# Grouping the 512-column matmuls ahead of the 256-column ones in the joined up and down projections

## The chip, the cores and the metric

The kernel runs on one NeuronCore of a Trainium2 chip. The metric is the device time of one execution in microseconds; the time shown is the median of repeated executions. Beside it stands one profiled execution, from which every duration in this text is read.

## The reference

Three transformer-like layers are applied to x, of shape (1, 256, 1024), in float32. Layers 0 and 1 are a mixer (retention or differential attention, with memory attention beside it) and a SwiGLU feed-forward block; layer 2 is a Mamba-2 and forgetting-attention mixer with a convolution-gated feed-forward block. What the change touches is the feed-forward part:

```
h = rms_norm(x, ffn_norm_w[layer]);  gu = h @ w_gate_up[layer]          # 1024 -> 5632: "up"
x = x + (silu(gu[..., :2816]) * gu[..., 2816:]) @ w_down[layer]         # 2816 -> 1024: "down"
# layer 2: h @ w_up, causal_depthwise_conv, silu(gate) * val, @ w_down
```

The tolerance wants more than one reduced-precision product gives, so every weight and every activation is held as a high part and a low part (high + low = the float32 value), and a product is high x high + high x low + low x high.

## The kernel before

Data are kept feature-major: a tile of an activation is 128 features by T = 256 tokens. The high and low parts of activation tile t lie side by side in `xw_parts` (the normed stream) or `act_parts` (the feed-forward's inner activation), so that 512 consecutive columns hold both. Weights arrive by DMA from SyncE's queue in a ring of four slots of 128 x 1024 (`ring_raw`); ScalarE copies the high part (L1225, `ring_hi`) and VectorE subtracts it to get the low part (L1735, `ring_lo`), three tiles ahead of TensorE. TensorE walks over one weight tile after another in `project` (L775); it waits for the tile's low part (`lo_done`) and for a free PSUM bank (`out_ready`), then runs over the tile's 128 x 128 blocks (8, or 6 in the third part of a down output). `last.then_inc(tile_done)` tells ScalarE and VectorE that the output can be read.

There are two ways to form a block's product. The ordinary one is three matmuls of 256 columns: high weights x high activation, high weights x low activation, low weights x high activation (L771, L772, L773). The joined one is used where `ph.halves(i, c)` holds: one matmul of 512 columns with the high weights over both activation parts into all 512 columns of the PSUM bank, and one of 256 columns with the low weights into the first 256 columns. VectorE and ScalarE add the two halves of the bank afterwards (`copy_low` and `swiglu_evac` in up, L1820 in down). Blocks with odd k run the low-weight matmul first (L766, L767), blocks with even k the 512-column one first (L769, L773), so the order in a tile is

```
H0 L0 | L1 H1 | H2 L2 | L3 H3 | ...      H = 512 columns, L = 256 columns
```

`halves` holds in up0 and up1 (44 tiles of 8 blocks each) and, in down0, down1 and down2, for seven of the eight outputs (each output is three tiles of 8, 8 and 6 blocks, all into one bank); the eighth output of down, up2 and all other projections use the ordinary three matmuls. The first tile of up and the first output of down also wait, block by block, for the activation (`ready(t)`). Every matmul has its own weight load (LDWEIGHTS), which the program issues ahead of it.

Of the kernel before, what the change touches and what calls it, by code (L numbers as in the profile page):

```python
# [23 lines left out]
P = 128  # L24
T = 256
DM = 1024
# [317 lines left out]
def program(nc, x_in, mem_in, params_in, consts_in, w, out):  # L344
# [9 lines left out]
    with ExitStack() as ctx:  # L354
# [3 lines left out]
        def sem(name):  # L358
            return ctx.enter_context(nc.semaphore(name))
# [5 lines left out]
        ring_hi, ring_lo = ring_parts[:, 0:RING * DM], ring_parts[:, RING * DM:2 * RING * DM]  # L365
# [25 lines left out]
        bank = [ctx.enter_context(nc.psum_tensor(f"bank{b}", [P, 512], f32)) for b in range(2)]  # L391
# [41 lines left out]
        tile_done = sem("tile_done")  # L433
# [50 lines left out]
        def tile(buf, k, width=T):  # L484
            return buf[:, ds(k * T, width)]
# [7 lines left out]
        def high(parts, k):  # L493

            return parts[:, ds(k * (2 * T), T)]
# [77 lines left out]
        for layer in range(3):  # L573
            for steps in PLAN[layer]:
                for kind, *key in steps:
                    k = (layer, *key)
# [28 lines left out]
        def norm_bank(n):  # L605

            first = min(number["norm", k] for _, k in number if type(k[0]) is str and k[1] == 1 and _ == "norm")
            count_ = sum(1 for _, k in number if type(k[0]) is str and k[1] == 1 and _ == "norm")
            return bank[7 if 0 <= n - first < count_ and (n - first) % 2 else 4]
# [81 lines left out]
        def _(sp):  # L691
# [44 lines left out]
            for name, n, _, _ in PHASES:  # L736
                ph = PH[name]
                body = 12 if ph.per == 3 else 4
                start = 2 if name == "kv" else 0
                if n // body - start > 1:  # L740
                    with sp.Fori(start, n // body) as i:
                        for c in range(body):
                            load(ph, i, c, body)
                elif n // body > start:
                    for c in range(body):
                        load(ph, start, c, body)
                for c in range(n // body * body, n):
                    load(ph, 0, c, n)
# [8 lines left out]
        def _(pe):  # L757
            mm = nc.tensor.matmul

            def products(ps, a, parts, t, start, stop, halves=False, low_first=False):  # L760

                w_hi, w_lo = ring_hi[:, a:a + P], ring_lo[:, a:a + P]
                if halves and low_first:
                    mm(ps[:, 0:T], w_lo, high(parts, t), start=False, stop=False)  # L766
                    return mm(ps[:, 0:2 * T], w_hi, tile(parts, 2 * t, 2 * T), start=False, stop=stop)  # L767
                if halves:
                    mm(ps[:, 0:2 * T], w_hi, tile(parts, 2 * t, 2 * T), start=start, stop=False)  # L769
                else:  # L770
                    mm(ps[:, 0:T], w_hi, high(parts, t), start=start, stop=False)  # L771
                    mm(ps[:, 0:T], w_hi, low(parts, t), start=False, stop=False)  # L772
                return mm(ps[:, 0:T], w_lo, high(parts, t), start=False, stop=stop)  # L773

            def project(ph, i, c, parts, ready, halfway=None):  # L775

                slot, g = ph.tile(i, c)
                n = ph.out(i, c)
                b = ph.bank(i, c)
                part = c % ph.per  # L780
                first = type(i) is int and i == 0
                pe.wait_ge(lo_done, g + 1)
                if part == 0 and c - 1 not in ph.wide:
                    freed = ph.freed(i, c)
                    if not (type(freed) is int and freed <= 0):
                        pe.wait_ge(out_ready, freed)
                last = None
                if ph.by_token(c):
                    second = c not in ph.wide
                    for k in range(4):  # L790
                        if halfway and k == 2:
                            halfway(c)
                        t = ph.inputs[4 * second + k]
                        a = slot * DM + k * T
                        w_hi, w_lo = ring_hi[:, a:a + T], ring_lo[:, a:a + T]
                        for tt in range(2):
                            o = bank[b][:, tt * T:(tt + 1) * T]
                            x_hi, x_lo = (m(parts, t)[:, tt * P:(tt + 1) * P] for m in (high, low))
                            mm(o, x_hi, w_hi, start=not second and k == 0 and tt == 0, stop=False)  # L799
                            mm(o, x_hi, w_lo, start=False, stop=False)  # L800
                            last = mm(o, x_lo, w_hi, start=False, stop=second and k == 3 and tt == 1)  # L801
                    last.then_inc(tile_done, 1)
                    return
                for k in range(ph.blocks[part]):
                    if halfway and k == ph.blocks[part] // 2:
                        halfway(c)
                    kk = part * 8 + k
                    t = ph.inputs[kk]
                    if first and c < ph.per:
                        ready(t)  # L810
                    a = slot * DM + k * P
                    end = part == ph.per - 1 and k == ph.blocks[part] - 1
                    last = products(bank[b], a, parts, t, kk == 0, end, ph.halves(i, c), k % 2 == 1)
                last.then_inc(tile_done, 1)

            def project_first_two(ph, parts, ready):

                for part in range(2):
                    for c in range(2):
                        pe.wait_ge(lo_done if part else first_lo, c + 1)  # L820
                        b = bank[ph.bank(0, c)]
                        for t in range(4 * part, 4 * part + 4):
                            if c == 0:
                                ready(t)
                            last = products(b, c * DM + t * P, parts, t, t == 0, t == KT - 1)
                        if part:
                            last.then_inc(tile_done, 1)
# [46 lines left out]
            def run(name, parts, ready, q=None, then=None, halfway=None):  # L874
                ph = PH[name]
                if name == "kv":
                    project_first_two(ph, parts, ready)
                for c in range(ph.body):
                    if name != "kv" or c >= 2:
                        project(ph, 0, c, parts, ready, halfway)  # L880
                    if name[:2] in ("kv", "in") and c == (3 if name == "kv" else 2):
                        root_by_token(q)
                    if c == (2 if name == "kv" else 0) and q is not None:
                        mean_square(q)
                    if then:
                        then(c)
                if name == "kv":
                    for c in range(ph.body):
                        project(ph, 1, c, parts, ready)
                elif ph.turns > 1:  # L890
                    with pe.Fori(1, ph.turns) as i:
                        for c in range(ph.body):
                            project(ph, i, c, parts, ready)
# [1463 lines left out]
```

## Time and profile before

| | us |
|---|---|
| median of 3 runs (1041.34 to 1041.59) | 1041.55 |
| the profiled execution | 1041.01 |
| its span, first to last instruction | 1039.2 |
| TensorE matmul busy, 7372 matmuls | 1025.1 (99%) |
| TensorE weight load busy, 7372 loads | 942.4 (91%) |
| VectorE busy | 796.5 (77%) |
| ScalarE busy | 635.4 (61%) |

Matmuls are pipelined: the duration shown for one (0.28 us for 256 columns) includes time in which the next one already runs, so the pace of TensorE is read from the distance between the starts of two matmuls and not from the durations. A granted clock of 1.00 is the 2.4 GHz level and 0.50 is the 1.2 GHz level.

### The profile page before, as it was taken

The page shows a single profiled execution, that of the slowest core. Times are in us where ns is not written, and L with a number is a line of the kernel's source. Part 1 is how long each engine was busy: PE and PEld are TensorE (multiplying, and loading weights), DVE is VectorE, ACT ScalarE, POOL GpSimd, SP SyncE. Part 2 cuts the span into 40 slices and gives each one's busy share as a digit, 9 for nine tenths or more (in the row PEclk, how much of TensorE's full clock was granted, in tenths as well). Part 3 has the DMA queues.
Part 4 walks back from the last instruction along what each step waited for, and adds up shares of the span by engine and source line. Part 5 has one row for each costly group of instructions (what it writes and reads, how often), then busy time and mean ns, then how long its engine had stood idle before and what let it go on. Part 6 is the DMA issues. An engine that isn't in the chain of part 4 may idle for free.

```text
span 1039.2 us, 21815 instructions
## 1 busy us (share of the span) xinstructions
PE 1025.1 (99%) x7372; PEld 942.4 (91%) x7372; DVE 796.5 (77%) x1301; ACT 635.4 (61%) x1188; POOL 236.8 (23%) x204
## 2 busy tenths in 40 slices
PE   8999999999999999999999999999999999999998
PEld 7989988888889898888888899999898999999988
DVE  6875897877665988988777569978968579999853
ACT  7754775665554667766666456766666666666532
POOL 3200044444110000244443110000201034444300
PEclk9999999999999999999999999999999999999999
DMA  8543465655665332655666654543333355555563
GB/s 299 184 140 94 129 224 192 186 191 179 199 187 184 122 103 71 212 189 184 194 186 186 200 186 155 166 159 123 112 132 122 131 165 193 182 182 182 179 204 104
DMA packets 52483, 174.36 MB, mean 168 GB/s; under 512 B 5952, under 2 KB 7232, under 8 KB 52288
## 3 DMA queue, kind: packets, MB, share of 16 engines
q1 hardware_dynamic: 52416, 173.46, 52.1%
q8 instruction: 43, 0.70, 0.3%
q14 instruction: 24, 0.20, 0.1%
HBM read 172.39 MB, written 1.05 MB: 167 GB/s over the span
## 4 chain that ended last, share of the span: by engine, by line
PE 55%; DVE 5%; ACT 2%; issue 1%; DMA 0%; DVEq 0%; SPq 0%; ACTq 0%
PE bank L773 7%; PE bank L771 6%; PE bank L772 6%; PE scores L773 4%; PE scores L769 4%; PE scores L767 4%; PE bank L767 3%; PE bank L769 3%; PE scores L772 2%; PE scores L771 2%; PE scores L766 2%; PE bank L766 2%; PE bank L799 2%; PE bank L800 2%; PE bank L801 2%; DVE ring_parts L1735 1%
## 5 line engine op out<-in xcount | busy, mean ns | idle before, releaser
L1735 DVE TENSOR_TENSOR ring_parts<-ring_raw,ring_parts 128x1024 fp32r<-128x1024 f32 (+2 forms) x343 | 421.4, 1232 | 34.6 <-ACT ring_parts L1225 28.9
L1225 ACT ACTIVATE ring_parts<-ring_raw 128x1024 fp32r<-128x1024 f32 (+2 forms) x343 | 341.5, 999 | 63.2 <-PE scores L767 28.1
L773 PE MATMUL bank<-xw_parts,ring_parts 128*128 128x256 f32 x648 | 182.2, 281 | 0.0
L771 PE MATMUL bank<-xw_parts,ring_parts 128*128 128x256 f32 x472 | 136.6, 289 | 0.3 <-DVE con L1880 0.2
L772 PE MATMUL bank<-xw_parts,ring_parts 128*128 128x256 f32 x472 | 133.4, 283 | 0.0
L773 PEld LDWEIGHTS bank<-xw_parts,ring_parts 128*128 128x128 f32 x648 | 123.4, 190 | 7.5
L799 PE MATMUL bank<-ring_parts,xw_parts 128*128 128x256 f32 x384 | 112.9, 294 | 0.2 <-DVE u L1923 0.2
L800 PE MATMUL bank<-ring_parts,xw_parts 128*128 128x256 f32 x384 | 108.5, 283 | 0.0
L801 PE MATMUL bank<-ring_parts,xw_parts 128*128 128x256 f32 x384 | 108.4, 282 | 0.0
L773 PE MATMUL bank<-act_parts,ring_parts 128*128 128x256 f32 x381 | 107.8, 283 | 0.0
L1655 POOL TENSOR_TENSOR act_parts<-tmp,act_parts 128x256 f32 (+1 forms) x66 | 61.7, 935 | 166.3 <-ACT act_parts L1301 166.3
L773 PE MATMUL scores<-xw_parts,ring_parts 128*128 128x256 f32 x352 | 98.6, 280 | 0.0
L771 PEld LDWEIGHTS bank<-xw_parts,ring_parts 128*128 128x128 f32 x472 | 90.3, 191 | 2.4 <-issue 1.5
L772 PEld LDWEIGHTS bank<-xw_parts,ring_parts 128*128 128x128 f32 x472 | 90.4, 192 | 0.1
L771 PE MATMUL bank<-act_parts,ring_parts 128*128 128x256 f32 x282 | 82.0, 291 | 1.8 <-DVE act_parts L1741 1.5
L772 PE MATMUL bank<-act_parts,ring_parts 128*128 128x256 f32 x282 | 80.4, 285 | 0.0
L799 PEld LDWEIGHTS bank<-ring_parts,xw_parts 128*128 128x128 f32 x384 | 73.2, 191 | 5.6 <-issue 5.4
L773 PEld LDWEIGHTS bank<-act_parts,ring_parts 128*128 128x128 f32 x381 | 73.2, 192 | 4.2
L1663 POOL TENSOR_TENSOR tmp<-tmp,rstd 128x256 f32<-128x256 f32 x44 | 74.2, 1686 | 9.4 <-ACT tmp L1306 9.3
L1651 POOL TENSOR_TENSOR scratch<-scratch 128x256 f32<-128x256 f32 x47 | 46.8, 995 | 120.1 <-ACT scratch L1236 118.7
L773 PEld LDWEIGHTS scores<-xw_parts,ring_parts 128*128 128x128 f32 x352 | 66.9, 190 | 7.5
L800 PEld LDWEIGHTS bank<-ring_parts,xw_parts 128*128 128x128 f32 x384 | 73.4, 191 | 0.1
(273 smaller groups left out, 2555.0 us busy)
## 6 DMA issues: line engine op xcount, KB each, us to landing
ring_raw<-w_up SPq DMA_DIRECT2D x132, 512.0 KB, 3.6
ring_raw<-w_in SPq DMA_DIRECT2D x85, 512.0 KB, 3.6
ring_raw<-w_down SPq DMA_DIRECT2D x48, 512.0 KB, 3.5
ring_raw<-w_down SPq DMA_DIRECT2D x24, 384.0 KB, 4.0
ring_raw<-w_oa SPq DMA_DIRECT2D x16, 256.0 KB, 2.6
ring_raw<-w_ob SPq DMA_DIRECT2D x16, 256.0 KB, 2.9
ring_raw<-w_oa SPq DMA_DIRECT2D x8, 512.0 KB, 3.6
ring_raw<-w_ob SPq DMA_DIRECT2D x8, 512.0 KB, 3.6
```

Of the source, the lines that this page charges most:

```text
L767: return mm(ps[:, 0:2 * T], w_hi, tile(parts, 2 * t, 2 * T), start=False, stop=stop)
L769: mm(ps[:, 0:2 * T], w_hi, tile(parts, 2 * t, 2 * T), start=start, stop=False)
L771: mm(ps[:, 0:T], w_hi, high(parts, t), start=start, stop=False)
L772: mm(ps[:, 0:T], w_hi, low(parts, t), start=False, stop=False)
L773: return mm(ps[:, 0:T], w_lo, high(parts, t), start=False, stop=stop)
L799: mm(o, x_hi, w_hi, start=not second and k == 0 and tt == 0, stop=False)
L800: mm(o, x_hi, w_lo, start=False, stop=False)
L801: last = mm(o, x_lo, w_hi, start=False, stop=second and k == 3 and tt == 1)
L1225: A(ring_hi[:, slot * DM:slot * DM + width], ring_raw[:, slot * DM:slot * DM + width], ACT.Copy).then_inc(hi_done, 1)
L1655: G.tensor_tensor(low(act_parts, f), two(prod, h), high(act_parts, f).bitcast(f32), SUB).then_inc(ffn_lo, 1)
L1663: G.tensor_tensor(two(gate_s, h), two(gate_s, h), rstd[:, :], MUL).then_inc(silu_scaled, 1)
L1735: V.tensor_tensor(ring_lo[:, a:b], ring_raw[:, a:b], ring_hi[:, a:b].bitcast(f32), SUB).then_inc(lo_done, 1)
```

## The change

Where `halves` holds, except for the first tile of an up phase and the first output (three tiles) of a down phase, `project` now calls a new function `grouped`. It takes the tile's blocks in groups of four (a six-block tile gives a group of four and one of two) and issues the 512-column matmuls of the group one after the other, then its 256-column ones. Operands, matmul count, PSUM bank and semaphores stay; the last matmul of a tile is now a 256-column one, where before it was a 512-column one.

```diff
+                if ph.halves(i, c) and not (first and c < ph.per):
+                    grouped(ph, bank[b], parts, slot, part).then_inc(tile_done, 1)
+                    return
                 for k in range(ph.blocks[part]):
...
+            def grouped(ph, ps, parts, slot, part):
+
+                n = ph.blocks[part]
+                for k0 in range(0, n, 4):
+                    group = range(k0, min(k0 + 4, n))
+                    for k in group:
+                        a, t = slot * DM + k * P, ph.inputs[part * 8 + k]
+                        mm(ps[:, 0:2 * T], ring_hi[:, a:a + P], tile(parts, 2 * t, 2 * T),
+                           start=part == 0 and k == 0, stop=False)
+                    for k in group:
+                        a, t = slot * DM + k * P, ph.inputs[part * 8 + k]
+                        last = mm(ps[:, 0:T], ring_lo[:, a:a + P], high(parts, t),
+                                  start=False, stop=part == ph.per - 1 and k == n - 1)
+                return last
```

The order in a tile becomes

```
H0 H1 H2 H3 | L0 L1 L2 L3 | H4 H5 H6 H7 | L4 L5 L6 L7
```

## Rows read from the trace of the kernel before

**Rows 1.** The page: busy us, share and instructions; granted clock in 40 slices
```profile
PE 1025.1 (99%) x7372; PEld 942.4 (91%) x7372; DVE 796.5 (77%) x1301; ACT 635.4 (61%) x1188; POOL 236.8 (23%) x204
...
PEclk9999999999999999999999999999999999999999
```

**Rows 2.** Stretches: engines' busy us, granted clock; up0, most of down0, half clock
```profile
core 0: us, PE busy (x) PEld busy (x) DVE busy (x) ACT busy (x) POOL busy (x), PEclk, DMA share, GB/s
...
141.00:280.00 139.00, 139.00 (x799) 121.29 (x798) 108.49 (x149) 86.87 (x147) 58.86 (x46) 1.00 0.60 187
280.00:314.47 34.47, 34.47 (x201) 30.07 (x199) 19.98 (x26) 16.07 (x22) 3.73 (x4) 1.00 0.63 197
...
11.70:13.50 1.80, 1.80 (x11) 1.80 (x10) 0.85 (x3) 1.80 (x5) 1.23 (x2) 0.50 1.09 443
```

**Rows 3.** Groups by line and shape, TensorE: the 512-column matmuls of even blocks
```profile
L769 PE MATMUL scores<-xw_parts,ring_parts 128*128 128x512 f32 x176 | 70.1, 398 | 0.5 <-DVE xw_parts L1741 0.5
L769 PE MATMUL bank<-xw_parts,ring_parts 128*128 128x512 f32 x176 | 69.7, 396 | 0.4 <-DVE xw_parts L1741 0.4
...
L769 PE MATMUL scores<-act_parts,ring_parts 128*128 128x512 f32 x132 | 52.2, 395 | 0.0
...
L769 PE MATMUL bank<-act_parts,ring_parts 128*128 128x512 f32 x99 | 39.1, 395 | 0.0
```

**Rows 4.** Timeline, TensorE: start us, duration us, engine, line; down0's joined blocks
```profile
289.62 0.39 PE L769 MATMUL bank<-act_parts,ring_parts 128*128 128x512 f32 x1
289.85 0.28 PE L773 MATMUL bank<-act_parts,ring_parts 128*128 128x256 f32 x1
289.96 0.28 PE L766 MATMUL bank<-act_parts,ring_parts 128*128 128x256 f32 x1
290.08 0.40 PE L767 MATMUL bank<-act_parts,ring_parts 128*128 128x512 f32 x1
290.32 0.40 PE L769 MATMUL bank<-act_parts,ring_parts 128*128 128x512 f32 x1
...
303.55 0.39 PE L769 MATMUL scores<-act_parts,ring_parts 128*128 128x512 f32 x1
```

**Rows 5.** Timeline, TensorE: a run of 256-column matmuls, then up0's first tile
```profile
134.82 0.28 PE L771 MATMUL scores<-act_parts,ring_parts 128*128 128x256 f32 x1
...
136.50 0.28 PE L773 MATMUL bank<-act_parts,ring_parts 128*128 128x256 f32 x1
136.62 0.40 PE L769 MATMUL bank<-xw_parts,ring_parts 128*128 128x512 f32 x1
...
138.04 0.39 PE L769 MATMUL bank<-xw_parts,ring_parts 128*128 128x512 f32 x1
```

**Rows 6.** Timeline, TensorE: joined blocks end, ordinary ones follow; down0, then down1
```profile
314.47 0.40 PE L767 MATMUL scores<-act_parts,ring_parts 128*128 128x512 f32 x1
314.70 0.28 PE L771 MATMUL bank<-act_parts,ring_parts 128*128 128x256 f32 x1
...
315.17 0.28 PE L772 MATMUL bank<-act_parts,ring_parts 128*128 128x256 f32 x1
...
611.55 0.40 PE L767 MATMUL bank<-act_parts,ring_parts 128*128 128x512 f32 x1
611.78 0.28 PE L771 MATMUL bank<-act_parts,ring_parts 128*128 128x256 f32 x1
...
612.26 0.28 PE L772 MATMUL bank<-act_parts,ring_parts 128*128 128x256 f32 x1
```

**Rows 7.** Timeline, TensorE: 256-column matmuls at the half clock
```profile
11.31 0.41 PE L771 MATMUL bank<-act_parts,ring_parts 128*128 128x256 f32 x1
...
13.23 0.41 PE L771 MATMUL bank<-act_parts,ring_parts 128*128 128x256 f32 x1
```

## The prediction

> **What bounds the kernel now.** I read the page first, for which engine is full; then the stretches, for whether it is full in the phases that change; then the groups by line, for how many matmuls are moved; then the timeline, for the pace. On the page TensorE's matmuls are busy for 99% of the span, VectorE for 77% and ScalarE for 61%, and the granted clock is at its upper digit in all forty slices [rows 1]. In the two stretches that the change is about the reader sees TensorE busy for 139.00 of 139.00 us (up0) and 34.47 of 34.47 us (down0), at a granted clock of 1.00, the 2.4 GHz level, with VectorE at 108.5 and 20.0 us [rows 2]. So there is no wait in them that could be taken away or put in, and VectorE has 22% and 42% to spare. The time of these phases is the sum of the distances between matmul starts, and nothing else.
>
> How many are concerned: the 512-column matmul of the even blocks stands in four groups, 176 + 176 + 132 + 99 = 583 [rows 3]. As many odd blocks go with them, so 1166 joined blocks. The code leaves out the first tile of up0 and up1 (2 x 8 blocks) and the first output of the three down phases (3 x 22), 82 blocks in all. 1084 blocks change their order: 172 groups of four in up (43 tiles x 2 groups x 2 phases), 90 groups of four in down (6 outputs x 5 x 3), and 18 groups of two. Check: 4 x 262 + 2 x 18 = 1084.
>
> The pace. From 289.62 to 303.55 us a quadruple H L L H comes 20 times, so it takes 13.93 / 20 = 0.6965 us [rows 4]. Its parts, from the starts of the first quadruple shown: H to L 0.23, L to L 0.11, L to H 0.12, H to H 0.24 [rows 4]; one quadruple is printed to 0.01 us only, and over the 20 in this stretch the two Ls together take 0.22 to 0.24, mean 0.230, and H to H takes 0.23 or 0.24, mean 0.2335. So H costs 0.2335 whichever kind follows it (0.6965 - 0.230 = 0.4665 for two), and L costs 0.115. A group of four blocks now costs 2 x 0.6965 = 1.393 us.
>
> What of this is columns: at a granted clock of 0.50 [rows 2] nine distances of a 256-column matmul take 13.23 - 11.31 = 1.92 us, 0.2133 each [rows 7], which is 1.2 columns per ns exactly. At twice the clock 256 columns are 0.1067 and 512 are 0.2133. H pays 20 ns above its columns, L 8 ns.
>
> **The change part by part.** It removes and adds no instruction: the same matmuls, each with its weight load, the same operands, one semaphore increment per tile. DMAs, ScalarE's and VectorE's programs and SyncE's queue are untouched, and no wait is moved past another: the tile's waits for its low weights and for the bank still stand ahead of the first matmul. Only the neighbours change. Per group of four blocks there were 2 each of H-H, H-L, L-L, L-H; now there are 3 H-H, 1 H-L, 3 L-L, 1 L-H.
>
> If the cost of a matmul hung only on its kind and its successor's, the group would be 4 x 0.2335 + 4 x 0.115 = 1.394, nothing against 1.393. The edit is worth nothing by that rule, and to move the time it must be the length of the runs that matters.
>
> Runs of H longer than two are nowhere in the trace. The second H of a pair, which has an H in front, costs what the first costs, which has an L in front: 0.23 to 0.24 both. That speaks for no gain from a third and a fourth. I take 0.2335 each, 0.934 for four; the bounds of the four are 4 x 0.2133 = 0.853 below (columns alone) and 0.934 + 0.0135 = 0.947 above, the latter from the joined blocks that follow a long run of L: eight matmuls take 138.04 - 136.62 = 1.42 us there and not 1.393 [rows 5], 27 ns more; I put half of that, 13.5 ns, on the four Hs in it.
>
> Runs of L longer than two are there. In the steady run L costs 0.120: fourteen distances in 136.50 - 134.82 = 1.68 us [rows 5], the same 256 columns that cost 0.115 in the mixed order. What such a run costs at its start, right behind an H as it would stand in the new order, is seen twice: the first four take 315.17 - 314.70 = 0.47 us behind the last H of down0, and 612.26 - 611.78 = 0.48 us behind that of down1 [rows 6]. In the mixed order four Ls are 4 x 0.115 = 0.460. My reading is that something beside the columns, which Hs give time for, keeps pace with L only at 0.120: it is hidden where no more than two Ls follow each other, and partly or wholly exposed in a run of four. Price per group: +10 ns by the first row, +20 ns by the second, and the bounds are 0 and +20. I take +10 ns, as here each run of four follows four Hs, the most slack the order can give, so the row nearer to the mixed order's 0.460 is the nearer one. Over 262 groups of four: 262 x 0.010 = +2.6 us, with the ends 0 and +5.2.
>
> The 18 groups of two are L-runs of two and H-runs of two, as before: 0, with 18 x 0.010 = 0.2 us at most either way.
>
> The end of a tile: the last matmul is now L, which starts 0.115 before the tile's successor and is shown with 0.28 us, so it ends 0.165 behind the successor's start; before, the last was H, starting 0.2335 before and shown with 0.40 [rows 4], so 0.1665. The evacuation starts at the same time. VectorE and ScalarE hide such differences in any case with the spare time above; if their cover were gone, it would be 2 ns per tile. Cost 0.
>
> Sum: +2.6 us. The profiled execution took 1041.01 us for a span of 1039.2, 1.8 us lying outside; it would become 1043.6. It stands 0.5 us under the median of the runs shown, so the forecast for the median is 1041.55 + 2.6 = 1044.2 us.
>
> The Trainium skill, "TensorE: Matmul & The Clock Gate", section "Back-to-back issue gap", puts an isolated warm gap at N/2.4 + 2.5 ns, that is 216 ns for 512 columns, and says that weight loads and matmuls share the spacing in a real stream. The measured 233.5 ns in the mixed order disagrees with the 216; taken at its word for a run of H it would be a gain, and it is priced below as a rival from the row of columns alone.
>
> **The rivals.**
>
> (a) Forecast: runs of four L are exposed. For it: 0.120 against 0.115 for the same matmul, and 0.47 and 0.48 at a run's start [rows 5, 6]. Against it: those runs alternate two loads of the high weights and one of the low, not four of the low, and they go on for longer than four. Time 1041.55 + 2.6 to 5.2: 1044.2 to 1046.8.
>
> (b) The order does not matter. The slack is elastic over a whole group: what four Ls lack, the four Hs behind them make up, and TensorE's mean pace stays 1.393 per group. For it: in the run of down0 the first four Ls take 0.1175 each, between the mixed 0.115 and the steady 0.120 [rows 5, 6], so some slack is carried from the Hs. Against it: the mixed blocks behind a long L run take more, not less [rows 5], so debts seem to be paid. The change doing nothing is this case. Time: -0.4 to +2 us, 1041.2 to 1043.5, middle 1041.6.
>
> (c) Faster, by one mechanism: L really costs 0.120 everywhere, and in the mixed order the lacking 5 ns is booked on H, as a start may be recorded ahead of the array's work. H is then 0.6965 / 2 - 0.120 = 0.228, and if a run of H shows that price while Ls behind it still start at the 0.47 for four, a group costs 4 x 0.228 + 0.47 = 1.382: -11 ns, x 262 = -2.9 us, 1038.7. It decides from the point where a run of H comes under 0.231 on average (4 x 2.5 ns pay the 10 ns of the Ls). Against it: in the mixed order both Hs of a pair cost the same, though only one has an L in front.
>
> (d) Faster by much: the 20 ns above the columns are the price of switching between kinds and fall in a run. Four Hs at columns alone are 0.853, four Ls 0.48: 1.333, -60 ns, x 262 = -15.7 us, 1025.8. H-H inside the present pairs speaks against it as directly as a row can.
>
> By the skill's 216 ns a group would be 4 x 0.216 + 0.48 = 1.344 and the estimate 1041.55 - 12.8 = 1028.7 us; the H-H distance of 0.23 to 0.24 in the trace does not agree.
>
> **How the numbers follow.** Chances: (a) 0.42, (b) 0.37, (c) 0.18, (d) 0.03. The predicted time is (a)'s, 1044.2. About 0.2% (2.1 us, 1039.5 to 1043.6) is what a measurement can tell from no change. Of (a) a part of 0.02 comes out just under it. So slower by over 0.2% has 0.40, within 0.2% 0.39, faster 0.21. The range reaches from (c)'s 1038.7 to (a)'s upper end 1046.8; beyond it lie (d), the tail of (c), and what the prices of H-runs might add above (27 ns per group would be +7.1), together under 0.2. (a)'s own range is 1043.6 to 1046.8.
>
> **What would show it.** In the timeline of a joined tile, four Hs then four Ls: the distance of the four Ls over 0.465 and the Hs at 0.233 to 0.235 confirm (a); a group of 1.393 +- 0.003 is (b), whatever the split; Hs under 0.231 are (c), under 0.220 (d). TensorE must stay busy throughout up and down, and the groups by line must show 1084 Hs and 1084 Ls under the two new lines. The phases other than up and down must keep their lengths. The prediction is wrong if up0 (44 tiles) changes by less than 0.5 us or becomes shorter, as (a) gives it 86 x 0.010 = 0.9 us.

## The result and the profile after

The changed kernel takes 1043.60 us (median of 12 runs, 1043.3 to 1044.1) against 1041.32 us (12 runs, 1040.7 to 1042.1) for the kernel before: 2.28 us slower, a ratio of 1.0022 with a 95% interval of 1.0014 to 1.0030. The forecast was 1044.2 us, +2.6 on the runs known then. The measured time is inside the stated range and just at the lower end of rival (a)'s own, 1043.6 to 1046.8.

The page of the changed kernel, busy us with shares and instructions, and the granted clock, answers [rows 1]:

```profile
span 1041.5 us, 21815 instructions
...
PE 1026.4 (99%) x7372; PEld 944.0 (91%) x7372; DVE 796.3 (76%) x1301; ACT 634.3 (61%) x1188; POOL 236.3 (23%) x204
...
PEclk9999999999999999999999999999999999999999
```

The instructions are the same in number, TensorE is as full and its clock as high; the span grew by 2.3 us. The stretches of up0 and down0, from the start of the second tile of up0 to the start of down0's last output (the same columns as in [rows 2]):

```profile
140.99:278.00 137.01, 137.01 (x782) 119.69 (x781) 106.16 (x146) 84.38 (x143) 57.90 (x45) 1.00 0.62 190
278.00:315.74 37.74, 37.74 (x219) 33.05 (x218) 22.26 (x29) 18.37 (x25) 4.68 (x5) 1.00 0.61 186
```

TensorE is busy for 174.75 of 174.75 us, so no wait appeared. Before, the same work ran from 141.03 (the row below) to 314.70 [rows 6], 173.67 us.

```profile
141.03 0.59 PE L769 MATMUL scores<-xw_parts,ring_parts 128*128 128x512 f32 x1
```

The stage has 86 + 30 = 116 groups of four, and 1.08 us / 116 = 9.3 ns a group. Up1 and down1 grew by 1.07 us in the same way, down2 by 0.23, and the three stages together by 2.4 us; the phases between them kept their lengths within 0.1 us.

How many were moved, by line and shape (line 826 is the 512-column matmul of the new function, 830 the 256-column one): 344 + 344 + 242 + 154 = 1084, as counted; line 830 has the same four counts.

```profile
L826 PE MATMUL scores<-xw_parts,ring_parts 128*128 128x512 f32 x344 | 94.3, 395 | 0.0
L826 PE MATMUL bank<-xw_parts,ring_parts 128*128 128x512 f32 x344 | 93.9, 394 | 0.0
...
L826 PE MATMUL scores<-act_parts,ring_parts 128*128 128x512 f32 x242 | 66.9, 394 | 0.0
...
L826 PE MATMUL bank<-act_parts,ring_parts 128*128 128x512 f32 x154 | 42.5, 394 | 0.0
```

The timeline of TensorE in up0 (start, time from the first start to the last end, line, count), which stands against [rows 4]:

```profile
150.98 1.09 PE L826 MATMUL bank<-xw_parts,ring_parts 128*128 128x512 f32 x4
151.91 0.64 PE L830 MATMUL bank<-xw_parts,ring_parts 128*128 128x256 f32 x4
152.38 1.09 PE L826 MATMUL scores<-xw_parts,ring_parts 128*128 128x512 f32 x4
153.31 0.63 PE L830 MATMUL scores<-xw_parts,ring_parts 128*128 128x256 f32 x4
153.79 1.09 PE L826 MATMUL scores<-xw_parts,ring_parts 128*128 128x512 f32 x4
```

A group takes 1.41 us (153.79 - 152.38) or 1.40 (152.38 - 150.98), where 2 x 0.6965 = 1.393 stood before: 0.93 in Hs and 0.47 in Ls, with H and L for a matmul of 512 and of 256 columns. The starts in the trace are finer than the printed 10 ns. Averaged over 240 groups of the changed kernel they give, in ns from each start to the next, and beside it the order before (quadruple H L L H, over 564 of them):

| | distances, ns | per 4 blocks |
|---|---|---|
| after | H 234.1 234.4 231.8 228.5, L 117.4 119.6 118.7 118.4 | 1402.8 |
| before | H 233.3, L 114.6 115.9, H 232.9 | 1393.4 |

So Ls cost 13 ns more per group, and Hs 4 ns less: the last H of a run of four is down at 228. 262 x 9.4 ns = 2.5 us, against 2.3 measured. That an H gets cheaper in a run was not in the forecast, and it is what the experiments follow up. In them a "cycle" is one run of Hs and the run of Ls behind it.

### The profile page after: what moved, and what is told of

Read it like the earlier page. It is cut to its first block, busy times and chain, and to the rows that moved or that the text cites. A ratio compares the mean times of both kernels' runs of the same rounds, so it can differ in the third digit from the quotient of the medians.

```text
span 1041.5 us, 21815 instructions
## 1 busy us (share of the span) xinstructions
PE 1026.4 (99%) x7372; PEld 944.0 (91%) x7372; DVE 796.3 (76%) x1301; ACT 634.3 (61%) x1188; POOL 236.3 (23%) x204
## 3 DMA queue, kind: packets, MB, share of 16 engines
HBM read 172.39 MB, written 1.05 MB: 167 GB/s over the span
## 4 chain that ended last, share of the span: by engine, by line
PE 56%; DVE 4%; ACT 2%; issue 1%; DMA 0%; DVEq 0%; SPq 0%; ACTq 0%
PE scores L826 7%; PE bank L826 6%; PE bank L771 6%; PE bank L773 6%; PE bank L772 6%; PE scores L830 4%; PE bank L830 3%; PE scores L773 3%; PE scores L771 3%; PE scores L772 2%; PE bank L799 2%; PE bank L800 2%; PE bank L801 2%; DVE ring_parts L1753 1%; ACT tmp L1541 1%
## 5 line engine op out<-in xcount | busy, mean ns | idle before, releaser
L771 PE MATMUL bank<-xw_parts,ring_parts 128*128 128x256 f32 x472 | 136.5, 289 | 0.3 <-DVE con L1898 0.2
L773 PE MATMUL bank<-xw_parts,ring_parts 128*128 128x256 f32 x476 | 134.5, 283 | 0.0
L772 PE MATMUL bank<-xw_parts,ring_parts 128*128 128x256 f32 x472 | 133.4, 283 | 0.0
L826 PE MATMUL scores<-xw_parts,ring_parts 128*128 128x512 f32 x344 | 94.3, 395 | 0.0
L826 PE MATMUL bank<-xw_parts,ring_parts 128*128 128x512 f32 x344 | 93.9, 394 | 0.0
L771 PEld LDWEIGHTS bank<-xw_parts,ring_parts 128*128 128x128 f32 x472 | 90.3, 191 | 2.4 <-issue 1.5
L773 PEld LDWEIGHTS bank<-xw_parts,ring_parts 128*128 128x128 f32 x476 | 91.1, 191 | 0.1
L772 PEld LDWEIGHTS bank<-xw_parts,ring_parts 128*128 128x128 f32 x472 | 90.4, 192 | 0.1
L773 PE MATMUL bank<-act_parts,ring_parts 128*128 128x256 f32 x304 | 85.9, 283 | 0.0
L771 PE MATMUL bank<-act_parts,ring_parts 128*128 128x256 f32 x282 | 81.5, 289 | 1.3 <-DVE act_parts L1759 1.1
L772 PE MATMUL bank<-act_parts,ring_parts 128*128 128x256 f32 x282 | 79.9, 283 | 0.0
L799 PEld LDWEIGHTS bank<-ring_parts,xw_parts 128*128 128x128 f32 x384 | 73.3, 191 | 5.6 <-issue 5.4
L1669 POOL TENSOR_TENSOR scratch<-scratch 128x256 f32<-128x256 f32 x47 | 46.3, 985 | 121.1 <-ACT scratch L1254 119.6
L800 PEld LDWEIGHTS bank<-ring_parts,xw_parts 128*128 128x128 f32 x384 | 73.4, 191 | 0.1
L801 PEld LDWEIGHTS bank<-ring_parts,xw_parts 128*128 128x128 f32 x384 | 73.3, 191 | 0.0
```

The costliest lines, as they stand in the source:

```text
L826: mm(ps[:, 0:2 * T], ring_hi[:, a:a + P], tile(parts, 2 * t, 2 * T), start=part == 0 and k == 0, stop=False)
```

## The experiments

### Runs of one, two and eight, and the change in up alone

```diff
-                for k0 in range(0, n, 4):
-                    group = range(k0, min(k0 + 4, n))
+                for k0 in range(0, n, 1):           # 2, and 8, in the next two
+                    group = range(k0, min(k0 + 1, n))
```

**Runs of one.** 

> The changed kernel with groups of one block instead of four: every tile is H L H L H L. Theory A (a 256-column matmul needs 0.120 us when it is sustained and 0.115 when no more than two follow each other, because a 512-column matmul leaves slack that is carried over only a few neighbours; the price grows with the length of the L run): with runs of one nothing is exposed, a pair of H and L costs 0.348 or a little less, so the time is that of the kernel before, 1041.3 us, or up to 0.5 us less. Theory B (what costs is the change of order itself, the first block of a pair always being H, or the 256-column matmul standing last in a tile): the time stays near that of the changed kernel, 1043.6 us. Theory C (every switch between the kinds costs a little, and long runs of H are what the changed kernel gains 4 ns on): twice as many switches as before, so slower than before, 1042.5 us or more.

Measured: 1044.04 us (12 runs against 35 of before at 1041.15), ratio 1.0026 [1.0015, 1.0036]. The executions didn't agree with each other, unlike those of every other kernel here: five took 1041.4 to 1042.4, five 1044.0 to 1044.3 and two about 1047. The profiled execution, 1042.04 us, is of the first kind. Its mean is 349.1 ns a block, against 696.7 / 2 = 348.35 before, but that mean hides two paces. Timeline, TensorE, starts 60 blocks apart in up1, then in down1:

```profile
461.15 0.39 PE L826 MATMUL scores<-xw_parts,ring_parts 128*128 128x512 f32 x1
...
481.95 0.39 PE L826 MATMUL scores<-xw_parts,ring_parts 128*128 128x512 f32 x1
...
573.65 0.40 PE L826 MATMUL bank<-act_parts,ring_parts 128*128 128x512 f32 x1
...
594.85 0.40 PE L826 MATMUL scores<-act_parts,ring_parts 128*128 128x512 f32 x1
```

Up takes 20.80 / 60 = 0.3467 us a block and down 21.20 / 60 = 0.3533. By the finer starts up0 and up1 stand at 346.7 ns throughout, 1.7 less than before, and all three downs at 353.3, 5 more: the same order of kinds, in one execution, is cheaper than before in one phase and dearer in the other. So theory A ("0.348 or a little less") holds in up and fails in down. Theory C (each switch costs) has the median on its side and up against it, where the order with the most switches is the cheapest. By the two paces the kernel would be 0.8 us over the one before.

**Runs of two.** 

> The changed kernel with groups of two blocks: H H L L H H L L. The cyclic order of kinds is the one of the kernel before, only shifted by one against the blocks and the tiles. Theory A: 1041.3 us, a ratio of 1.000 within 0.0005, with 0.6965 us per four matmuls. Theory B (which block or which kind comes first or last in a tile matters): 1043.6 us.

Measured: 1041.26 us, ratio 1.0000 [0.9992, 1.0009], and 696.7 ns per H H L L. Theory B falls: an L last in the tile, or H always first in a block's pair, costs nothing. What remains of the change is the length of the runs. Up and down have the same 696.7 here.

**Runs of eight.** 

> The changed kernel with the whole tile as one group: eight H, then eight L (six and six in the third part of down). Theory A: the second four Ls of a run cost the steady 0.120 each, so a tile of eight blocks has 0.474 + 0.480 = 0.954 us in Ls; if the Hs stay at 0.233 each the tile takes 2.82 us against 2.787 before, 30 ns more, and over 131 such tile equivalents in up and down +4 us: 1045.3 us. Rival A2 (in a long run an H comes down to 0.228, as the fourth H of a group does in the changed kernel): Hs 0.929 + 4 x 0.228 = 1.841, tile 2.795, +8 ns: 1042.4 us, less than the changed kernel's 1043.6. Theory C (switches cost): fewer switches, at or under 1041.3.

Measured: 1042.20 us, ratio 1.0008 [1.0000, 1.0017]: dearer than before, but cheaper than the changed kernel by 1.4 us. Timeline, TensorE, one cycle:

```profile
149.62 2.00 PE L826 MATMUL bank<-xw_parts,ring_parts 128*128 128x512 f32 x8
151.46 1.12 PE L830 MATMUL bank<-xw_parts,ring_parts 128*128 128x256 f32 x8
152.42 2.00 PE L826 MATMUL scores<-xw_parts,ring_parts 128*128 128x512 f32 x8
```

The Hs take 1.84 us and the Ls 0.96. In ns, mean over 120 cycles: H 233.4 235.6 228.4 232.4 230.7 226.7 226.7 226.7, L 113.3 119.2 120.0 120.0 120.0 120.0 120.0 120.0. The last three Hs are all at 226.7, which is (512 + 32) / 2.4, as 120.0 is (256 + 32) / 2.4. Theory A (H at 233 wherever it stands) falls here, and so does theory C, by which fewer switches give 1041.3 or less; rival A2 comes out within 0.2 us. Call 226.7 and 120.0, where such a run settles, the plain prices. Eight of each are 8 x 346.7 = 2773; this order takes 2793 and the order before 2787. So these two mixes cost more than their plain prices, and the question is how much more at each run length.

**Up alone.** The new function is called in up only.

```diff
-                if ph.halves(i, c) and not (first and c < ph.per):
+                if ph.halves(i, c) and ph.name[:2] == "up" and not (first and c < ph.per):
```

> The change in the up phases alone, the down phases as before. Every theory that puts the loss on the group of four, wherever it stands, gives 172 of 262 groups: 172 x 9.4 ns = 1.6 us, so 1042.9 us. If the loss sits in down (an accumulation over three tiles, 512-column matmul no longer last before the read), it is 1041.3 us; if up alone has it, 1043.6 us.

Measured: 1042.76 us, ratio 1.0016 [1.0007, 1.0025], 1.6 us over before, as 172 groups at 9.4 ns give. The loss belongs to the group and not to down alone; in the trace of the changed kernel a group takes 1403 ns in up and 1401 in down, against 1393 before.

### The plain prices: what one matmul costs away from the other kind

**Every low-weight matmul at 512 columns.**

```diff
-                        last = mm(ps[:, 0:T], ring_lo[:, a:a + P], high(parts, t),
+                        last = mm(ps[:, 0:512], ring_lo[:, a:a + P], tile(parts, 2 * t, 512),
```

> The changed kernel with 512 columns in every low-weight matmul too (low weights against both activation parts, so the low x low product is added), so the grouped blocks are one unbroken run of 512-column matmuls. It asks for the price of a 512-column matmul away from any 256-column one. Theory D (each matmul costs its columns plus a fixed 32 array cycles, (N + 32) / 2.4 ns, and the 233 ns of the kernel before belongs to the mixing): 226.7 ns each, 1.813 us for eight. Rival (233 ns is the pace at which 512 columns come, whoever the neighbours are, as the prediction took it): 233 ns, 1.864 us for eight. The phases grow by about 1084 x 0.107 = 116 us in either case.

One execution: 1155.82 us, beside one of before at 1042.37, which stands beside the next three kernels as well. They ask for distances in the trace, not for times. Timeline, TensorE, of up0:

```profile
150.52 1.07 PE L826 MATMUL bank<-xw_parts,ring_parts 128*128 128x512 f32 x4
151.42 1.07 PE L830 MATMUL bank<-xw_parts,ring_parts 128*128 128x512 f32 x4
152.33 1.07 PE L826 MATMUL bank<-xw_parts,ring_parts 128*128 128x512 f32 x4
153.24 1.07 PE L830 MATMUL bank<-xw_parts,ring_parts 128*128 128x512 f32 x4
154.14 1.07 PE L826 MATMUL bank<-xw_parts,ring_parts 128*128 128x512 f32 x4
```

154.14 - 150.52 = 3.62 us for sixteen, 226 each; by the finer starts all sixteen places stand at 226.7. So 233 is no pace of the 512 columns. It is what they cost beside Ls.

**Low-weight matmuls of 288, then of 224 columns** (the same line with 288 and 224 for 512).

> The changed kernel with 288 instead of 256 columns in the low-weight matmuls of the grouped blocks (32 columns of the next half are added to, so the result changes). It asks what the 120 ns of a sustained 256-column matmul are. Theory D (columns plus 32 cycles): a 256-column matmul grows by 13.3 ns, four in a group from 0.474 to about 0.527 us. Rival F (a floor of 120 ns that each weight load needs beside the running matmul, hidden once the columns take longer): columns cost 0.455 ns each at the mixed pace, 131 ns, or 120 if only the floor binds; four in 0.48 to 0.524, and the group's loss against the mixed pace disappears.

> The changed kernel with 224 columns in the low-weight matmuls of the grouped blocks (the last 32 tokens lack that product). Theory D: (224 + 32) / 2.4 = 106.7 ns sustained, four in a group 0.474 - 0.053 = 0.421 us. Rival F (a floor set by the weight load): still 0.47 to 0.48 for four, since the floor does not shrink with the columns; where the floor is 110 ns, the shortest spacing that fresh weights have shown for 128-column matmuls, 0.44.

One execution each: 1056.28 us and 1037.04 us. Timelines, TensorE, one group of 288 and one of 224:

```profile
152.31 0.69 PE L830 MATMUL bank<-xw_parts,ring_parts 128*128 128x288 f32 x4
152.84 1.09 PE L826 MATMUL scores<-xw_parts,ring_parts 128*128 128x512 f32 x4
153.76 0.69 PE L830 MATMUL scores<-xw_parts,ring_parts 128*128 128x288 f32 x4
```

```profile
152.27 0.60 PE L830 MATMUL bank<-xw_parts,ring_parts 128*128 128x224 f32 x4
152.71 1.10 PE L826 MATMUL scores<-xw_parts,ring_parts 128*128 128x512 f32 x4
153.65 0.60 PE L830 MATMUL scores<-xw_parts,ring_parts 128*128 128x224 f32 x4
```

Four of 288 columns take 0.525 us (mean). That lies between theory D's 0.527 and the upper end of rival F, 0.524, and does not part them; each of the middle two takes 132.5 ns, nearer D's 133.3 than F's 131. Four of 224 columns take 0.440, not D's 0.421: 100.0, 113.6, 111.4 and 114.7. A floor of 120 is out by this, as it wanted 0.47 or more. A floor of 110 gives just the 0.44, but it leaves open why 256 columns settle at 120.0. So D holds for the plain prices at 512 and 256 columns and fits at 288, and at 224 something near 111 to 115 ns holds instead, whose nature isn't shown. The Hs beside those rise to 234.5 on average. Set against plain prices of (columns + 32) / 2.4, a cycle of four H and four short ones costs an excess of 11 ns at 288 columns, 16 at 256 and 44 at 224, and none at 512. In these four runs the mix is the dearer the more unequal the two kinds are; how much of the 44 is a mix's excess is open, since no run of 224 is long enough to show its plain price.

### Half the weights in the low matmuls

```diff
+                        r = P if k == n - 1 else P // 2
-                        last = mm(ps[:, 0:T], ring_lo[:, a:a + P], high(parts, t),
+                        last = mm(ps[0:r, 0:T], ring_lo[:, a:a + r], high(parts, t),
```

> The changed kernel with 64 instead of 128 weight columns in the low-weight matmuls of the grouped blocks, except the last block of each tile (output partitions 64 to 127 lack those products). The moving columns stay 256. If the 13.3 ns above the columns, or the floor, come from bringing the next weights in, the spacing before such a matmul shrinks: with theory D's 32 cycles as a quarter of 128 weight columns, to (256 + 16) / 2.4 = 113.3 ns; under rival F to the columns' pace of 115 ns or less. If the 32 cycles belong to the matmul and not to its weights, the spacing stays 117 to 120 ns.

One execution: 1039.85 us. The group fell to 1388 ns: Ls 464 (from 474), Hs 924 (from 929). The Ls stand at 114.6 to 116.6, between the 113.3 and the 117 of the two readings. That could be a smaller plain price or a smaller excess, so the same edit was run with groups of eight, where sustained prices show.

> Groups of eight with 64 instead of 128 weight columns in the low-weight matmuls, except the last block of each tile (output partitions 64 to 127 lack those products). In groups of four this took the group from 1.402 to 1.388 us. Two readings are left for those 14 ns. Theory L (the excess of a mixed run over 226.7 and 120.0 comes from the weight loads of the short matmuls, which take nearly as long as the matmul they go beside and push into the long ones behind; halved, they no longer do): sustained Ls, the fourth to seventh of a run, still stand at 120.0 ns, and the excess of a cycle of sixteen falls from 20 ns to under 8, with the first five Hs behind Ls close to 226.7. Theory M (the 32 cycles above the columns shrink with the weights): sustained Ls at 113.3 ns, and the first Hs behind Ls as costly as with full weights, 233, 236, 228, 232, 231. The median, with theory L 1041.3 minus 0.5 to 1.5 us; with theory M 1042.2 - 131 x 7 x 0.0067 = 1036.1 us.

Measured: 1037.92 us (before 1040.99), ratio 0.9970 [0.9957, 0.9982]. Timeline, TensorE:

```profile
152.33 2.00 PE L826 MATMUL scores<-xw_parts,ring_parts 128*128 128x512 f32 x8
154.17 1.08 PE L831 MATMUL scores<-xw_parts,ring_parts 128*64 128x256 f32 x8
155.09 1.09 PE L826 MATMUL scores<-xw_parts,ring_parts 128*128 128x512 f32 x4
```

Eight Ls in 0.92 us, where full weights took 0.96. In ns: H 233.5 235.6 228.6 232.3 231.0 226.7 226.4 225.9, L 117.7 116.4 113.6 113.3 113.1 113.6 113.3 119.0. Sustained Ls stand at 113.3 = (256 + 16) / 2.4, as theory M says: of the 32 array cycles above the columns, half go with half of the weight columns. Theory L wanted these Ls at 120.0 and an excess under 8 ns, and falls on both: the excess of a cycle rose from 20 to 33 ns, for which theory M's time of 1036.1 was too low.

That the Hs behind Ls are as dear as with full weights is weaker evidence than it looks, because the last L of each tile, the one next to the Hs, kept its full weights. The groups of four have both cases. Behind three half-weight Ls and a full one the first two Hs take 233.3 and 234.6; behind four half-weight Ls they take 231.7 and 230.0, where the changed kernel has 233.9 and 234.9 at the same place in the tile. So the weights of the L next to the Hs do show in the Hs' distances. The sum of those cycles still lies 24 ns above its plain prices, against 16 with full weights: lighter Ls did not lower the excess.

### The excess by run length

**Runs of three**, the first diff with 3.

> The changed kernel with groups of three (three, three and two in a tile of eight). Above the pure prices of 226.7 for H and 120.0 for L, a cycle of n H and n L cost 2.3 ns at n = 1, 3.4 at n = 2, 16 at n = 4 and 20 at n = 8 in the traces. Theory G (the excess sits in the first five Hs behind Ls, 7, 9, 2, 6 and 4 ns in the runs of eight, and about 7 ns come back in the first Ls behind an H, so that it grows with n and then stands still): a cycle of three costs 7 + 9 + 2 - 8 = 10 ns give or take 3; a tile has two of these and one of 3.4, 23 ns against 13.6 before, over 131 tiles +1.3 us: 1042.5. Rival (odd runs behave as runs of two): 1041.3. Rival (the worst is at three): 1043.5 or more.

Measured: 1042.60 us, ratio 1.0014 [1.0005, 1.0023]. A tile takes 2796.6 ns, 23 above its plain prices, as theory G has it; both rivals, 1041.3 and 1043.5 or more, are out. Timeline, TensorE, one tile:

```profile
152.72 0.85 PE L826 MATMUL scores<-xw_parts,ring_parts 128*128 128x512 f32 x3
153.41 0.52 PE L830 MATMUL scores<-xw_parts,ring_parts 128*128 128x256 f32 x3
153.76 0.86 PE L826 MATMUL scores<-xw_parts,ring_parts 128*128 128x512 f32 x3
154.46 0.52 PE L830 MATMUL scores<-xw_parts,ring_parts 128*128 128x256 f32 x3
154.81 0.63 PE L826 MATMUL scores<-xw_parts,ring_parts 128*128 128x512 f32 x2
155.28 0.40 PE L830 MATMUL scores<-xw_parts,ring_parts 128*128 128x256 f32 x2
155.51 0.86 PE L826 MATMUL scores<-xw_parts,ring_parts 128*128 128x512 f32 x3
```

**Mirrored groups of four**, so that runs of eight arise across the group's and the tile's ends:

```diff
+                for k in range(4):
+                    high_part(k)
+                for k in range(n):
+                    low_part(k)
+                for k in range(4, n):
+                    last = high_part(k)
```

> Groups of four with every second one turned round: H H H H, L L L L L L L L, H H H H, so that, across the tile's end, runs of eight H and eight L alternate. Which blocks stand in a group and where a tile ends differ from the kernel with groups of eight; only the run lengths are the same. Theory G (run lengths alone decide): 20 ns of excess per cycle of sixteen, as with groups of eight, 1042.2 us, faster than the changed kernel by 1.4 us. If the place of the tile's end or the length of a group matters: 1043.6 or another time.

Measured: 1042.14 us, ratio 1.0009 [1.0000, 1.0018]. Two tiles' Hs now meet, and the trace has the sixteen distances of the runs of eight again, each within 0.3 ns (233.3 235.9 228.3 232.5 230.8 226.7 226.7 226.7, 113.3 119.1 and six of 120.0):

```profile
151.87 1.09 PE L824 MATMUL bank<-xw_parts,ring_parts 128*128 128x512 f32 x4
152.80 1.07 PE L824 MATMUL scores<-xw_parts,ring_parts 128*128 128x512 f32 x4
153.71 1.12 PE L829 MATMUL scores<-xw_parts,ring_parts 128*128 128x256 f32 x8
154.66 1.55 PE L824 MATMUL scores<-xw_parts,ring_parts 128*128 128x512 f32 x6
```

So at eight neither the tile's end nor which blocks stand in the run matters. Together, in ns over plain prices of 226.7 and 120.0:

| run length | excess per cycle | per 8 blocks | time, us over before | ratio |
|---|---|---|---|---|
| 1 | 0 in up, 6.6 in down | 0 and 53 (19 on average) | +2.9 (by the profiled paces +0.8) | 1.0026 |
| 2 (and before) | 3.4 | 14 | +0.1 | 1.0000 |
| 3, 3, 2 | 7 to 10; 6 for the two | 23 | +1.3 | 1.0014 |
| 4 (the change) | 16 | 32 | +2.3 | 1.0022 |
| 8 | 20 | 20 | +1.05 | 1.0008 |

From two to four the excess of a cycle grows with the run, and at eight it is little more than at four. In the runs of eight it sits in the first five Hs, so per block it should fall again behind some five; five to seven were not run. Of the lengths from two to eight, two is the cheapest per block and four the dearest. A run of one doesn't fit this row: it is the cheapest of all in up and the dearest in down, so run length alone doesn't decide there, and what does isn't shown.

None of these orders beats the kernel before. All that an order could win, if none goes under the plain prices, is its own 14 ns per eight blocks: 135 x 14 = 1.9 us. Runs of one won up's share of that in the profiled execution, 688 blocks x 1.7 ns = 1.2 us, and lost 396 x 4.9 ns = 1.9 us in down. Runs of one in up with the old order in down, an estimated 1040 us, was not run.

**Runs of one again.**

> The kernel with groups of one again, whose twelve executions took 1041.4 to 1042.4 (five), 1044.0 to 1044.3 (five) and 1046.8 to 1047.5 (two), while its profiled one took 1042.0 at 349.0 ns per block. This asks whether one execution falls into a slower pace of TensorE in one phase and keeps it. Theory: the alternating order has a second, slower pace that it can be kicked into, 2.5 us apart as one up phase (344 blocks) at 356 ns per block instead of 349; a profile of such an execution would show H at 236 to 240 ns through one whole phase. If the profile is again the fast one this stays open.

Measured: 1042.34 us, ratio 1.0015 [1.0005, 1.0025]; six executions took 1041.9 to 1042.8 and two 1044.3. The profile is once more of the first kind, with the same two paces, 346.7 ns per block in up and 353.3 in down. If one up phase of an execution ran at down's pace, it would take 344 x 6.6 ns = 2.3 us more, about the step from 1042 to 1044, and two such phases 4.5 us, near the step to 1047. That is an estimate: no profile shows such an execution, and what it does stays open.

## Why the prediction came out

The number came out: +2.6 us forecast, +2.3 measured, slower. The mechanism behind it did not.

- That no wait is in these phases and that the time is the sum of the distances: held, 174.75 busy of 174.75 us. Up0 was to grow by 0.9 us and grew by 0.83, from 120.02 to 120.86 us between the start of its second tile and the first matmul of down0.
- The count of 1084 blocks and 262 groups of four: held. The 18 groups of two and the tile's end at nothing: held, by the runs of two.
- The step that failed is the reading of [rows 4 to 6]: "H costs 0.2335 whichever kind follows it", L 0.115, with 120 as a floor of sustained Ls that Hs hide. In place of it: away from the other kind L costs 120.0 and H 226.7, both (columns + 32) / 2.4, and the starts of a mix are shifted against these, Ls early and Hs late, with a few ns lost on top. That the two Hs of a pair show alike was taken as proof that neighbours don't matter; in the runs of eight the first two Hs are nearly alike as well, 233 and 236, and only from the sixth on do they stay at 226.7.
- Its own sign was met in half: the four Ls came over 0.465 (0.474), the Hs at 0.2322 each and not at 0.233 to 0.235. They lie between (a) and the 0.231 of (c).
- Two terms were mis-sized, with opposite signs. Four Ls were taken at 0.470 and took 0.474; the bound of 0.480 held. Four Hs were taken at 0.934 and took 0.929. The misses of +4 and -5 ns nearly cancel, on a difference of 9.4 ns, so the closeness of the sum is luck.
- Rival (c) had the plain price of L right and that of H nearly (0.228 for 0.2267). It failed in letting the whole run of four Hs show that price, where only the fourth does (0.2285), behind 0.234, 0.234 and 0.232.
- Rival (b), that the order doesn't matter, fails for runs of four by 9.4 ns a group and holds for runs of two. Rival (d) is out: the cheapest H of a run of four stands at 0.228, and in runs of any length at 0.226 to 0.227.
- The row that should have warned is the first of up0 [rows 5]: eight matmuls behind a long run of L at 1.42 us. I used it as an upper bound for H. By the finer starts its four Hs take 234, 237, 235 and 235, which is 7 to 10 ns over their plain price each, and its four Ls 473 together: Hs dear behind Ls is what it shows.

The bound of the range on this side, +5.2 us, rested on [rows 6] and would have been reached had the Hs stayed at 0.2335 with Ls at 0.480.

## What to carry to other kernels

Before reordering matmuls of two sizes, find the plain price of each in a run of its own kind; the distances inside a mix are shifted between neighbours and can be compared only as sums over a whole cycle. Where the plain prices already make 99.5% of the mix, an order can win no more than the rest, unless it goes under them, and here a run of four lost twice what a run of two did. An excess that grows over the first few of a run and then stops is small in short runs and spread thin in long ones, so one size tried says little about the next. And an average over phases can hide two paces: the alternating order ran nowhere at its mean of 349 ns, but at 346.7 in up and at 353.3 in down.

## What the hardware showed that was not expected

- In fp32r, with a fresh weight load for each and in a run of its own kind, a matmul at a granted clock of 1.00 costs its columns plus 32 array cycles: 226.7 ns at 512 columns, 120.0 at 256, and 132.5 (the rule gives 133.3) in the middle of four at 288. With 64 weight columns it is 16 cycles, 113.3 ns. At 224 columns and 128 weights the rule no longer holds: 100 to 115 ns for 106.7.
- The Trainium skill, "TensorE: Matmul & The Clock Gate", section "Back-to-back issue gap", has N/2.4 + 2.5 ns for an isolated gap, 215.8 ns at 512 columns. The unbroken run of 512-column matmuls measured 226.7, so the 2.5 doesn't carry over to a stream that changes its weights each time. The section "Weight-path perf modes — Fast Weight Load (FWL) and DoubleRow" puts a fast weight load at 128/4 = 32 cycles and keeps it for full 128-column weights that are not FP32; the measured 32 cycles, and 16 for 64 weight columns, have the size of a quarter of the weight columns all the same. That the time above the columns is that load is an inference; the runs show only how it scales.
- The first five Hs behind a run of eight Ls cost 233, 236, 228, 232 and 231 ns before 226.7 is reached. Why isn't shown. The tile's end is excluded, since the mirrored order has it elsewhere. Halved weights in the Ls took 2 and 5 ns off the first two Hs where the L next to them had them too, but did not lower the excess of a cycle; the Hs' own weight loads were not varied.
- The strictly alternating order H L H L has two paces in one execution: 346.7 ns a block in both up phases, exactly the plain prices, and 353.3 in the three down phases. The kernel with it also ran at more than one time: twenty executions lie at 1041.4 to 1042.8 (eleven), 1044.0 to 1044.4 (seven) and 1046.8 to 1047.5 us (two). No profile caught the slower ones.
